# Moving a folded Fourier stage into the projection stage of an encoder layer

### What is the reference?

```python
u = _rmsnorm(h, norm1_g)
z = u @ w_in                                  # 1024 -> 3*384 + 384 + 256
...
xf = z[..., 3 * c0 + POOL_WIDTH:]             # the last 256 columns
a = gb * _short_conv(gc * xa, conv_w)
p = _multiscale_pool(xp, pool_w, pool_scale)
uh = xf.astype(jnp.float32).reshape(B_, L, FOURIER_HEADS, FOURIER_HEAD_DIM).transpose(0, 2, 1, 3)
f = jnp.fft.fft2(uh, axes=(-2, -1), norm="ortho").real   # over tokens and over the 64 columns of a head
mix = jnp.concatenate([_rms(a), _rms(p), _rms(f)], axis=-1) * mix_g
h = h + mix @ w_out
h = h + swiglu(_rmsnorm(h, norm2_g))          # then the final norm
```

### Which lines change?

1. The transform over a head's 64 columns is multiplied into the Fourier columns of `w_in` at the start, by 16 matmuls (four banks); `xf` then holds, for each head, cosine components (128 columns with columns 0 and 32 of each head) and sine components. `w_in` has two fewer panels to split.
2. Tokens are separated into even and odd ones, and each folded with its partner, which gives ten tiles for the prompt (four whole and one of a few rows for each parity) and four for the sample. This happens inside round five, between its panels; in that round the four tiles of Fourier columns come first.
3. Only the frequencies 0 to L/4 are computed: two chunks of 260 for the prompt, one of 134 for the sample. Sums and differences of the even and odd halves, and of cosine and sine parts, give the four quarters of the spectrum.
4. Tables are stored in DRAM as high and low parts; GpSimd's queue loads them into ten SBUF slots where `w_in` lay, without a split on chip.
5. The stage `fourier` is gone as a block; its work ends the block of `project`, where the first mix rows and panels of the output projection are split too.

```diff
-KCH, NCH = 344, 3
-K2 = L2 // 2
+KCH, NCH = 260, 2
+K2 = 134
+NK2 = L2 // 4 + 1
...
+            def head_folds():
+                pe.wait_ge(wf_landed, 32)
+                for n in range(8, 12):
+                    pe.wait_ge(fold_lo, n - 3)
+                    out = bank[:, n % 4, :].rearrange("p (k b n) -> p k b n", k=2, b=2)
+                    for k in range(2):
+                        at = (2 * (n - 8) + k) * P
+                        for j in range(2):
+                            ins = pe.matmul(out[:, k, :, 64 * j:64 * j + 64], wf[:, j, at:at + P],
+                                            heads.rearrange("p (b n) -> p b n", b=2), start=True, stop=True)
+                    ins.then_inc(fold_done, 1)
...
-                pe.wait_ge(w_lo_done, (4, 8, 9, 11)[i])
-                if i == 2:
-                    pe.wait_ge(fold_lo, 8)
+                pe.wait_ge(w_lo_done, (3, 6, 9, 9)[i])
+                pe.wait_ge(fold_lo, 8 if i < 3 else 12)
...
+            def turn(q):
+                at, n, _, _, _ = PIECES[q]
+                pe.wait_ge(xf_landed[q], (32, 32, 80, 64, 80)[q])
+                if q < 2:
+                    pe.wait_ge(xf_read, tile(NBLK, NT - 1) + 2)
+                elif q == 2:
+                    pe.wait_ge(folded_made, 3)
+                else:
+                    pe.wait_ge(folded_made, 6)
+                for i in range(n):
+                    src = at + (n - 1 - i if q < 2 else i)
+                    ins = pe.matmul(there(q)[:, i, :], reversal[:, :], partner[:, src, :], start=True, stop=True)
+                ins.then_inc(turned, 1)
...
-                pe.wait_ge(u_lo_made, 2 * tile(r, NT - 1) + 2)
+                if not more:
+                    for t in range(NT):
+                        pe.wait_ge(u_lo_made, 2 * tile(r, t) + 2)
+                        four(r, t)
+                else:
+                    pe.wait_ge(u_lo_made, 2 * tile(r, NT - 1) + 2)
...
-                for t in range(NT):
...
+                    if not more:
+                        for p in {0: (0, 1), 2: (2,), 8: (3, 4)}.get(i, ()):
+                            turn(p)
+                if more:
+                    for t in range(NT):
+                        four(r, t)
...
+            def transform(x, ti, tab, rows, out, first, last):
+                for a in range(3):
+                    w = [part[0:rows, ti, a, :] for part in x]
+                    ins = split_product(pe, out[:, a, :], w, [tab[0:rows, h, a // 2, :] for h in range(2)],
+                                        first(a), last)
+                ins.then_inc(t_used, 1)
+                return ins
+
+            pe.wait_ge(x_lo_made, 10)
+            pe.wait_ge(table2_landed, 64)
+            for i, ti in enumerate(STEPS2):
+                transform(x2, ti, t2[i], (P, 5, P, 4)[i], accumulated(0, i // 2), lambda a: i % 2 == 0 and a == 0, i % 2 == 1)
+            pe.wait_ge(read_act, 9 * (NBLK + 1))
+            pe.wait_ge(gated_made, 3 * NBLK + 3)
+            for ch in range(NCH):
+                for i, ti in enumerate(STEPS1):
+                    if ch and i == 0:
+                        pe.wait_ge(evened, 2)
+                    if ch and i == 5:
+                        pe.wait_ge(combined, 4)
+                    pe.wait_ge(t_landed[i], 16 * (ch + 1))
+                    transform(x1, ti, t1[i], (P, P, P, P, 5, P, P, P, P, 4)[i], accumulated(1 + ch, i // 5),
+                              lambda a: i % 5 == 0, i % 5 == 4)
+    return seam, feed
 
 
```

The split on ScalarE and the folding on VectorE, and where they stand in round five:

```diff
+            def piece_hi(q):
+                at, n, x, to, _ = PIECES[q]
+                act.wait_ge(folded_made, 3 * q + 3)
+                act.activation(x[0][:, to:to + n, 0:2, :],
+                               here[:, at:at + n, :].rearrange("p t (c n) -> p t c n", c=2), ACT.Copy).then_inc(x_hi_made, 1)
+                act.activation(x[0][:, to:to + n, 2, :], partner[:, at:at + n, 0:P], ACT.Copy).then_inc(x_hi_made, 1)
...
                 for i in range(12):
                     t, q = i // 4, i % 4
+                    if not more and i == 4:
+                        act.wait_ge(panel_done, 12 * r + 4)
+                        for p in range(3):
+                            piece_hi(p)
+                    elif not more and i == 9:
...
+            def piece_fold(q):
+                at, n, _, _, _ = PIECES[q]
+                dve.wait_ge(turned, q + 1)
+                x, y = here[:, at:at + n, :], partner[:, at:at + n, 0:P]
+                pairs = lambda a: a.rearrange("p t (j n) -> p t j n", j=2)
+                dve.memset(pairs(y)[:, :, :, 0:2], 0.0)
+                dve.tensor_tensor(pairs(y)[:, :, :, 2:64], pairs(x[:, :, P:2 * P])[:, :, :, 2:64],
+                                  pairs(there(q)[:, 0:n, P:2 * P])[:, :, :, 2:64], ALU.subtract).then_inc(folded_made, 1)
+                dve.wait_ge(folded_made, 3 * q + 1)
+                dve.tensor_tensor(x, x, there(q)[:, 0:n, :], ALU.add).then_inc(folded_made, 1)
+                dve.wait_ge(folded_made, 3 * q + 2)
+                dve.tensor_copy(pairs(x[:, :, P:2 * P])[:, :, :, 2:64], pairs(x[:, :, 0:P])[:, :, :, 2:64])\
+                    .then_inc(folded_made, 1)
+
+            def piece_lo(q):
+                at, n, x, to, _ = PIECES[q]
+                for i, (c, src) in enumerate(((slice(0, 2), here[:, at:at + n, :].rearrange("p t (c n) -> p t c n", c=2)),
+                                              (2, partner[:, at:at + n, 0:P]))):
+                    dve.wait_ge(x_hi_made, 2 * q + 1 + i)
+                    dve.tensor_tensor(x[1][:, to:to + n, c, :], src, x[0][:, to:to + n, c, :].bitcast(F32), ALU.subtract)\
+                        .then_inc(x_lo_made, 1)
...
+                if not more:
+                    dve.wait_ge(transposed, 2 * tile(r, NT - 1) + 2)
+                    dve.memset(here[:, NT_ALL - 2:NT_ALL, :], 0.0)
+                    dve.memset(partner[:, NT_ALL - 2:NT_ALL, :], 0.0).then_inc(cleared, 1)
+                    piece_fold(0)
+                    piece_fold(1)
...
+                    if not more and t == 0:
+                        piece_fold(2)
+                    if not more and t == 2:
+                        piece_lo(3)
+                        piece_lo(4)
...
+                    if not more and t < 2:
+                        for q in ((0, 1, 2), (3, 4))[t]:
+                            (piece_lo, piece_fold)[t](q)
```

The loads of the tables, and the end of the block on GpSimd and VectorE:

```diff
+            def load_table(ch, i):
+                pool.dma_start(t1[i].rearrange("p h a n -> p (h a n)"), c["table1"][ch, i, :, :]).then_inc(t_landed[i], 16)
+
+            pool.wait_ge(panel_done, 12 * NBLK + 8)
+            for i in range(4):
+                pool.dma_start(t2[i].rearrange("p h a n -> p (h a n)"), c["table2"][i, :, :]).then_inc(table2_landed, 16)
+            for i in range(EARLY):
+                load_table(0, i)
+            pool.wait_ge(panel_done, 12 * NBLK + 12)
+            for i in range(EARLY, NT_ALL):
+                load_table(0, i)
+            pool.nop().then_inc(feed.m_used, 2)
+            for s in range(2):
+                n = STAGES[s][3]
+                pool.wait_ge(combined, 2 * s + 2)
+                if s:
+                    pool.wait_ge(feed.f_stored, 64 * s)
+                for m, op in ((0, ALU.subtract), (1, ALU.add)):
+                    pool.tensor_tensor(staged[:, 0:2, m, 0:n], sums[:, :, m, 0:n], sums[:, :, 2, 0:n], op).then_inc(f_made, 1)
+                store_stage(pool, s, feed.f_stored)
+                if s == 0:
+                    for i in range(NT_ALL):
+                        pool.wait_ge(t_used, 4 + i + 1)
+                        load_table(1, i)
+            for k in range(KD):
+                feed.square_mix(pool, k)
+
...
+            def combine(s):
+                n = STAGES[s][3]
+                dve.wait_ge(evened, s + 1)
+                dve.wait_ge(t_used, HALF_BY[2 * s + 1])
+                even, odd = sums[:, 0, :, 0:n], accumulated(s, 1)[:, :, 0:n]
+                dve.tensor_tensor(sums[:, 1, :, 0:n], even, odd, ALU.subtract).then_inc(combined, 1)
+                dve.tensor_tensor(even, even, odd, ALU.add).then_inc(combined, 1)
+                dve.wait_ge(combined, 2 * s + 2)
+                if s:
+                    dve.wait_ge(feed.f_stored, 64 * s)
+                for m, op in ((0, ALU.add), (1, ALU.subtract)):
+                    dve.tensor_tensor(staged[:, 2:4, m, 0:n][:, :, ::-1], sums[:, :, m, 0:n], sums[:, :, 2, 0:n], op)\
+                        .then_inc(f_made, 1)
+                if s == 2:
+                    for m, op in ((0, ALU.subtract), (1, ALU.add)):
+                        dve.tensor_tensor(staged[:, 0:2, m, 0:n], sums[:, :, m, 0:n], sums[:, :, 2, 0:n], op)\
+                            .then_inc(f_made, 1)
+                    dve.wait_ge(f_made, 12)
+
+            dve.nop().then_inc(feed.w_lo_made, RING)
+            dve.nop().then_inc(feed.m_lo_made, 2)
+            combine(0)
+            for q in START:
```

(127 more changed lines are left out.)

583 lines of the change are left out of this document (163 added, 420 removed).

### Where does the old version spend its time?

The page is one execution under the profiler, slowest core; times in us unless marked ns, Lnnn a source line. Parts: engine busy times, 40 slices in busy tenths (PEclk is TensorE's granted clock), DMA queues, the critical chain, the costliest instruction groups (busy, mean ns, idle before and its releaser), DMA issues. The chain is left out here.

```text
span 2506.3 us, 32442 instructions
## 1 busy us (share of the span) xinstructions
PE 2404.3 (96%) x11786; PEld 2151.6 (86%) x11786; DVE 1498.8 (60%) x2280; ACT 871.3 (35%) x1454; POOL 352.4 (14%) x509
## 2 busy tenths in 40 slices
PE   7999999788999899999999999999999999999997
PEld 4887888687888789999999999899999888888886
DVE  4443545556655475655855556755565675686775
ACT  4111211133232343333433333433333333544543
POOL 0110110006344001111011111111111000100101
PEclk9999999887999899999999999999999999999999
DMA  5647862355254546666577664555554776687874
GB/s 189 211 125 177 216 191 71 97 176 196 101 191 173 178 154 227 222 203 202 169 227 222 222 200 163 167 175 179 183 164 148 265 239 191 211 308 226 271 231 140
DMA packets 214569, 476.14 MB, mean 190 GB/s; under 512 B 27089, under 2 KB 64499, under 8 KB 205982
## 3 DMA queue, kind: packets, MB, share of 16 engines
q1 hardware_dynamic: 186813, 342.21, 41.1%
q0 software_dynamic: 27616, 132.11, 17.7%
HBM read 379.12 MB, written 164.31 MB: 217 GB/s over the span
## 5 line engine op out<-in xcount | busy, mean ns | idle before, releaser
L80 PE MATMUL gu_bank<-v_form_hi_sb,gu_hi_sb 128*128 128x428 f32 (+1 forms) x1848 | 661.8, 358 | 19.0 <-DVE u_sb L1950 7.2
L81 PE MATMUL gu_bank<-v_form_lo_sb,gu_hi_sb 128*128 128x428 f32 (+1 forms) x1848 | 659.6, 357 | 0.0
L82 PE MATMUL gu_bank<-v_form_hi_sb,gu_lo_sb 128*128 128x428 f32 (+1 forms) x1848 | 659.2, 357 | 0.0
L1784 ACT ACTIVATE gu_hi_sb<-unit_raw_sb 128x512 fp32r<-128x512 f32 x462 | 285.9, 628 | 361.2 <-PE gu_bank L82 360.5
L1884 DVE TENSOR_TENSOR gu_lo_sb<-unit_raw_sb,gu_hi_sb 128x512 fp32r<-128x512 f32 x462 | 311.1, 686 | 157.0 <-ACT gu_hi_sb L1784 157.0
L80 PEld LDWEIGHTS gu_bank<-v_form_hi_sb,gu_hi_sb 128*128 128x128 f32 x1848 | 348.4, 189 | 38.0 <-issue 13.3
L82 PEld LDWEIGHTS gu_bank<-v_form_hi_sb,gu_lo_sb 128*128 128x128 f32 x1848 | 348.8, 189 | 11.4
L81 PEld LDWEIGHTS gu_bank<-v_form_lo_sb,gu_hi_sb 128*128 128x128 f32 x1848 | 348.7, 189 | 10.5
L80 PE MATMUL gu_bank<-gu_hi_sb,act_hi_sb 128*128 128x512 f32 x770 | 300.2, 390 | 2.5 <-issue 2.5
L82 PE MATMUL gu_bank<-gu_hi_sb,act_lo_sb 128*128 128x512 f32 x770 | 300.3, 390 | 0.0
L81 PE MATMUL gu_bank<-gu_lo_sb,act_hi_sb 128*128 128x512 f32 x770 | 300.2, 390 | 0.0
(11 more groups left out here) (210 smaller groups left out, 3293.0 us busy)
## 6 DMA issues: line engine op xcount, KB each, us to landing
unit_raw_sb<-gu_sums SPq DMA_DIRECT2D x264, 256.0 KB, 4.1
unit_raw_sb<-w_gu_q SPq DMA_DIRECT2D x198, 256.0 KB, 2.7
gu_sums<-w_gu_q POOLq DMA_DIRECT2D x24, 1408.0 KB, 14.2
unit_raw_sb<-down_sums SPq DMA_DIRECT2D x132, 256.0 KB, 3.5
act_raw_sb<-act_forms SPq DMA_DIRECT2D x154, 192.0 KB, 3.6
unit_raw_sb<-w_down_q SPq DMA_DIRECT2D x99, 256.0 KB, 3.2
act_raw_sb<-act_forms SPq DMA_DIRECT2D x77, 256.0 KB, 3.9
down_sums<-w_down_q POOLq DMA_DIRECT2D x12, 1408.0 KB, 13.6
```

What stands on the lines that cost most here:

```text
L80: pe.matmul(out, w[0], x[0], start=first, stop=False, skip_group_check=True)
L81: pe.matmul(out, w[0], x[1], start=False, stop=False, skip_group_check=True)
L82: return pe.matmul(out, w[1], x[0], start=False, stop=last, skip_group_check=True)
L1784: act.activation(w_hi[:, s, :], raw[:, s, :], ACT.Copy).then_inc(w_hi_made, 1)
```

### What were the times without the change?

| what | value |
|---|---|
| median of 3 runs | 2507.24 us (2506.97 to 2509.03) |
| profiled execution: its time / its span | 2507.93 us / 2506.3 us |
| mean granted TensorE clock | 0.975 |
| TensorE matmul busy | 2404.3 us (96%) |
| TensorE weight load busy, mean of one (128x128) | 2151.6 us (86%), 188 to 189 ns |
| VectorE / ScalarE / GpSimd busy | 1498.8 (60%) / 871.3 (35%) / 352.4 us (14%) |
| DMA | 476.14 MB, mean 190 GB/s |
| TensorE idle from 0 to 62 us, longest | 18.2 us, 8.9 us before the first transpose |

### Did it help?

Change in run time: -1.6%.

The changed kernel takes 2465.8 us (median of four runs, 2464.82 to 2467.66), 0.9837 of the time before (95% interval 0.982 to 0.9854): 41 us less. The profiled execution spans 2462.9 us, 43.4 less than before.

The account below looks back on a forecast made before the run. TensorE was taken to set the time where the change acts. Added terms of 52 + 7 + 11 + 10 + 16 = 96 us against 121 removed gave 25 us less, 2482 us; predicted 2483 us, range 2471 to 2499.

Parts of the forecast that it names:

- the whole old stage: Fourier stage between the first stage's last matmul and the next stage's first: all removed from TensorE's path, about 121 us.
- no wait for folded tiles: Round five: the sum held no wait for folded tiles; such waits may cost a few us more, 5 in the slower case.
- prompt's transform: Merged stage on TensorE: 180 added matmuls of 260 columns at 289 ns each, 52 us.
- reversals: Between round five's panels: 14 reversals, each recorded as two; 15 us at 535 ns, taken as 11 us.
- folding of the heads: Into w_in: 16 matmuls, two records each, at most 14 us at 424 ns, taken as 10 us.
- sample's 36 matmuls: Sample's transform: 36 matmuls of 134 columns, at least a weight load's 189 ns each, 7 us.
- waits for tables: Second chunk's ten table loads: no wait in the sum; 27 us more on that chunk if they hold half the rate.
- end of the stage to the next matmul: Serial: VectorE's last combination about 5 us before four mix splits, GpSimd's squares 8, handover 3; 16 us in all.
- 205 GB/s: Second chunk's ten loads, 532 KB each: needed rate, one per 2.6 us; the old stage averaged 173 GB/s.

### Why was the prediction wrong?

The forecast was 25 us less, 2483 us, with a range of 2471 to 2499; the kernel took 2465.8 us, 41 us less. The direction and the place were right, the size was not.

**The main cause of the gain is that the reading back, folding and splitting of the Fourier tiles, and the first table loads, are laid inside round five.** With the whole changed arithmetic kept (parity fold, heads in `w_in`, split tables) but the Fourier tiles read back, folded and split, and the tables loaded, only behind round five, the kernel took 2501.5 us. Putting that work between the round's panels therefore brings 35.7 us (33.8 through the kernels before beside each), measured against an order that does all of it in one go behind the round; an order like the old stage's, with most of the folds beside the first chunk, might lose less, so this is the merge's worth against a strict order and not against the best one. The trace of that run shows where it goes: TensorE waits 31.3 us for the rows of `xf`, which in the changed kernel land while the panels run. Here the prediction was right: it took the whole old stage away and put no wait for folded tiles in its place, and in round five none was measured.

**The other parts bring little by themselves.** In the old stage, leaving out the head product took 5.7 us off, leaving out 132 of the 360 transform matmuls 4.8 us, and storing the tables in two parts added about 3 us. Together that is about 7 us, and the changed kernel without the merge is 7.5 us faster than the kernel before. That the two agree may be chance: the parts need not add up, and each of the first two runs gave less than the work it took out, one beside a new wait of 5.9 us, the other at a lower clock. The old stage was paced by a chain of load, split and split through three slots: with fewer matmuls TensorE's wait for the low parts grew from 15.1 to 21.3 us, and the mean granted clock of the stage fell from 0.79 to 0.71.

**The step that failed: matmuls were priced by the duration of a record.** The prediction took the prompt's transform as 180 matmuls at 289 ns, 52 us, because a 256-column matmul's record lasts 289 ns; it took about 27. The reversals (11 us) and the folding of the heads (10 us) were priced in the same way, and the sample's 36 matmuls (7 us) by the 189 ns of a weight load's record, though they started 0.11 us apart. But consecutive records overlap: with 260 columns they last 0.28 us and start 0.12 us apart at the full clock. The kernel before showed this too. This row is of its old stage from 540 to 550 us (TensorE's busy time and count stand first, then the other engines, the granted clock, the DMA share and rate):

```profile
540.00:550.00 10.00, 9.58 (x61) 9.29 (x60) 4.23 (x7) 3.16 (x6) 1.45 (x2) 0.99 0.45 137
```

At a granted clock of 0.99 it ran 61 matmuls in 9.6 busy us, 0.16 us each, while their records lasted 0.32 us. The Trainium skill says in Perfetto Trace Analysis, section Tensor Engine Instruction (MATMUL, LD_WEIGHTS), that the profiler does not observe the end of a matmul but computes it from the size of the instruction and a delay of SBUF. The trace agrees insofar as ends lie behind the next starts; it does not show the true ends. The terms one by one:

| term | predicted | measured |
|---|---|---|
| prompt's transform, without waits | 52 us | about 27 us (13.4 and 15.2, less 1.2 of short waits) |
| sample's transform | 7 us | 4.6 us |
| reversals in round five | 11 us | about 2.6 us net (8.8 more in front, less 6.2 at the start) |
| heads folded in at the start | 10 us | 3.5 us for the matmuls; round one begins 6.2 us later |
| waits for tables | none | 11.6 us |
| end of the stage to the next matmul | 16 us | 25.7 us |
| sum | 96 us | about 78 us (with the 6.2) |

Most of the rest of round one's delay comes from the longer chain of splits in front of it: the first product for the meta tokens starts at 33.6 instead of 30.1 us, behind two waits for VectorE's splits of 3.5 and 1.5 us where there was one of 2.5.

**Right in kind, too small: the serial end.** The prediction had VectorE's combination, the last four mix splits, GpSimd's squares and a handover: 16 us. They took 25.7. The combination began at 534.1 and not at 528.6, because VectorE's stream has two mix splits in front of it whose rows came late (ScalarE's copy of the even sums, which the combination needs as well, stood behind the last of these rows, at 532.55). The squares took 9.3 us and not 8, and the handover from the last square to the next matmul took 5.8 us where 2.9 were seen before.

**Missed: the wait for the second chunk's tables.** The prediction asked whether the DMA queues could hold 205 GB/s for them. The wait came from order: GpSimd issues these loads behind the sample's combination and store, so the first went out at 504.6 us, although the first slot came free about 492. In the 6.5 us from 493.5 to 500.0 the queues moved 32 GB/s, and from 501 to 529 they moved 352: the rate that was doubted held. With the loads put first in GpSimd's stream they went out earlier, but panels then landed later, TensorE waited 10.9 us for a copy by ScalarE, and the time stayed at 2467.1 us.

**TensorE's count is only half on the path in the new stage.** With every transform matmul issued twice the kernel took 12.9 us more for 216 matmuls; at 0.12 us apart they are 26 us of work. So even the 25 us that the prediction put too much on the matmuls would partly have vanished in the waits. It is still more than the 4.8 us that 132 matmuls gave in the old stage, so the fewer matmuls of the parity fold are worth more beside the merge than alone, and the gains of the parts overlap.

**Left open.** How much of the 25.7 us at the end is due to the full DMA queues and how much to the order in VectorE's stream was not tried, and neither was a kernel that reads the second chunk's tables without waiting for a slot. How the merge's 35.7 us divide into folding early and loading tables early was not separated either. With both undone the trace shows 31.3 us of waits for `xf` and 4.4 us for tables, but the first 20.4 of the 31.3 us fell while fourteen table loads were on the same queues (12.8 us from issue to landing for 512 KB of `xf`, against 2.3 us for 128 KB with the queues quiet), so the two can't be told apart from it.

### What carries over to other kernels?

Price added matmuls by the step between the starts of neighbours at the clock of that stretch, from the timeline or from a window's count, never by the mean duration of a record. When several parts of a change each remove work from a stage that is paced by a chain through few buffers, each gives little alone; look for what stands at the stage's start and can be laid under the stage before it. And when a stage is merged into its neighbour, read the in-order streams of the helper engines to its end, since one late row in front of a combination holds up all that follows.

### What did the runs show of the hardware that was not expected?

- A small transfer can be slow to land among large ones. Landings in the kernel after, from 486 to 529 us (what, queue, count, KB each, median us to landing):

```profile
w_in_split_sb<-table POOLq DMA_DIRECT2D x13, 520.0 KB, 10.9
...
mixT<-mix_tails_sb SPq DMA_DIRECT2D x1, 24.0 KB, 17.1
mix_g_cols_sb<-mix_g_cols SPq DMA_DIRECT2D x1, 4.0 KB, 17.1
```

  The 24 KB of the tails, issued at 500.8 us, took 17.1 us, longer than the 520 KB of a table took at the median, and a 4 KB load issued behind it took as long; from 501 to 529 us the queues moved 352 GB/s. The other store of tails in this kernel, issued at 416.1 us in a stretch of 41 GB/s, landed in 2.1 us. The first mix rows are loaded only behind them, at 518.0 us.
- The granted clock fell while TensorE was busy. It was 1.00 from 484.8 to 489.6 us, through the sample's matmuls of 134 columns (TensorE busy 4.46 of 4.80 us), then 0.53 from 489.6 to 493.0, about the 1.2 GHz level, with TensorE busy all the time by its records, and 0.99 after that. At the low level matmuls of 260 columns started 0.22 us apart.
- Matmuls with 4 or 5 rows of weights started 0.11 us apart with 134 columns, the same as those with 128 rows.
